# Joining the set-up to the first block and folding the first norm into its latents and queries

**Profiler page.** The page is one execution under the profiler, slowest core; times in us unless marked ns, Lnnn a source line. Parts: engine busy times, 40 slices in busy tenths (PEclk is TensorE's granted clock), DMA queues, the critical chain, the costliest instruction groups (busy, mean ns, idle before and its releaser), DMA issues.

```text
span 2003.8 us, 25161 instructions
## 1 busy us (share of the span) xinstructions
PE 1960.2 (98%) x9983; PEld 1601.6 (80%) x9983; DVE 941.2 (47%) x1632; ACT 706.0 (35%) x1131; POOL 745.2 (37%) x308
## 2 busy tenths in 40 slices
PE   6999999999999999999999999999999999999998
PEld 5878777788888877767888888878888888888886
DVE  3426775732225476775522333254655555233332
ACT  4444444543333355564222222232222232222221
POOL 2225222356664322214444444422222145444441
PEclk7999999999999999999999999989999999999999
DMA  5214122223333211112333333222222133333331
GB/s 149 66 53 116 47 59 53 53 69 96 97 104 108 84 53 54 57 40 80 99 95 95 95 95 95 84 73 74 59 58 64 43 85 105 95 95 95 95 95 53
DMA packets 267557, 159.62 MB, mean 80 GB/s; under 512 B 6089, under 2 KB 265393, under 8 KB 267442
## 3 DMA queue, kind: packets, MB, share of 16 engines
q1 hardware_dynamic: 267442, 158.02, 27.3%
HBM read 155.91 MB, written 2.10 MB: 79 GB/s over the span
## 4 chain that ended last, share of the span: by engine, by line
PE 93%; DVE 4%; ACT 1%; issue 1%; POOL 0%; ACTq 0%; DVEq 0%
PE bank L244 35%; PE bank L753 6%; PE bank L755 6%; PE bank L754 6%; PE bank L2270 3%; PE bank L2272 3%; PE bank L2271 3%; PE bank L2301 3%; PE bank L1623 3%; PE bank L601 2%; PE bank L1625 2%; PE bank L1624 2%; PE bank L603 2%; PE bank L602 2%; PE bank L924 1%; PE bank L1673 1%
## 5 line engine op out<-in xcount | busy, mean ns | idle before, releaser
L227 POOL TENSOR_TENSOR weight_lo<-weight_stage,weight_hi 128x1024 fp32r<-128x1024 f32 x303 | 744.8, 2464 | 1228.7 <-ACT weight_hi L217 1227.3
L217 ACT ACTIVATE weight_hi<-weight_stage 128x1024 fp32r<-128x1024 f32 x303 | 319.3, 1056 | 324.3 <-PE bank L244 256.5
L2021 DVE TENSOR_TENSOR x_t<-x_t,bank 128x512 f32<-128x512 f32 x128 | 82.3, 684 | 266.6 <-PE bank L244 266.6
L244 PE MATMUL bank<-hidden_hi,weight_lo 128*128 128x512 f32 x512 | 202.0, 395 | 0.0
L244 PE MATMUL bank<-hidden_lo,weight_hi 128*128 128x512 f32 x512 | 201.8, 394 | 0.0
L244 PE MATMUL bank<-hidden_hi,weight_hi 128*128 128x512 f32 x512 | 201.8, 394 | 0.0
L753 PE MATMUL bank<-a_hi,weight_lo 128*128 128x512 f32 (+1 forms) x464 | 196.9, 424 | 3.4 <-DVE a_lo L346 3.4
L244 PE MATMUL bank<-a_hi,weight_lo 128*128 128x512 f32 x512 | 199.8, 390 | 0.0
L244 PE MATMUL bank<-a_lo,weight_hi 128*128 128x512 f32 x512 | 199.4, 390 | 0.0
L244 PE MATMUL bank<-a_hi,weight_hi 128*128 128x512 f32 x512 | 199.3, 389 | 0.0
L755 PE MATMUL bank<-a_hi,weight_hi 128*128 128x512 f32 (+1 forms) x464 | 182.0, 392 | 0.0
(11 more groups left out here) (325 smaller groups left out, 3540.6 us busy)
## 6 DMA issues: line engine op xcount, KB each, us to landing
weight_stage<-in_mlp_w SPq DMA_DIRECT2D x128, 512.0 KB, 3.9
weight_stage<-in_w_in SPq DMA_DIRECT2D x57, 512.0 KB, 3.8
weight_stage<-in_hg_w_in SPq DMA_DIRECT2D x32, 512.0 KB, 4.0
weight_stage<-in_sb_w_qkv SPq DMA_DIRECT2D x24, 512.0 KB, 3.7
weight_stage<-in_w_mkv SPq DMA_DIRECT2D x8, 512.0 KB, 3.8
weight_stage<-in_w_out SPq DMA_DIRECT2D x8, 512.0 KB, 3.8
weight_stage<-in_sb_w_o SPq DMA_DIRECT2D x8, 512.0 KB, 3.7
weight_stage<-in_hg_w_o SPq DMA_DIRECT2D x8, 512.0 KB, 3.7
```

The costliest lines, as they stand in the source:

```text
L217: act.activation(self.hi[slot][:, :], self.stage[slot][:, :], ACT.Copy).then_inc(self.hi_done, 1)
L227: pool.tensor_tensor(self.lo[slot][:, :], self.stage[slot][:, :], self.hi[slot][:, :].bitcast(F32), ALU.subtract).then_inc(self.split_done, 1)
L244: last = pe.matmul(out, l, r, start=n == 0, stop=n == 3 * len(pairs) - 1)
L2021: dve.tensor_tensor(S.x[:, t, :], S.x[:, t, :], S.ps[4 + r % 2 * 2 + m][:, :], ALU.add).then_inc(added, 1)
```

**Timings so far.**

| what | value |
|---|---|
| time, median of 3 runs | 2009.83 us (2009.5 to 2011.51) |
| profiled execution, own time | 2005.85 us |
| its span in the profile | 2003.8 us |
| PE busy | 1960.2 us (98%) |
| VectorE (DVE) busy | 941.2 us (47%) |
| ACT busy | 706.0 us (35%) |
| POOL busy | 745.2 us (37%) |
| mean granted TensorE clock | 0.989 |
| ACT rounding of one weight unit (L217) | 1056 ns, 303 times |
| POOL low part of one weight unit (L227) | 2464 ns, 303 times |
| chain that ended last | PE 93%, DVE 4%, ACT 1%, issue 1% |

**Reference program.**

```python
def hybrid_layer(x, mem, cos, sin, norm_g, w_in, ...):
    h = rmsnorm(x, norm_g)                 # x: 512 tokens x 1024, f32
    proj = h @ w_in
    (q_lat, kv_lat, k_pe, c_b, c_c, c_u, q_mem, g_attn, g_conv, g_mem, r) = split_cols(proj, IN_SIZES)
    q = rmsnorm(q_lat, q_norm_g) @ w_uq    # 8 heads of 96
    kv = rmsnorm(kv_lat, kv_norm_g) @ w_ukv
    k = concat(k_nope, broadcast(k_pe))
    q = rope_tail(rmsnorm(q, q_head_g), cos, sin)
    k = rope_tail(rmsnorm(k, k_head_g), cos, sin)
    o_attn = attention(q, k, v) * silu(g_attn)
    o_conv = c_b * short_conv(c_c * c_u, conv_w, conv_b) * silu(g_conv)
    mq = rmsnorm(q_mem, mem_q_g); m_k = rmsnorm(m_k, mem_k_g)   # memory of 256 tokens
    o_mem = softmax(mq @ m_k) @ m_v * silu(g_mem)
    ...                                    # gated mix of the three, y @ w_out
    return x + y @ w_out
```

**Modification.** The set-up block is gone; its work opens the first block. x comes in four transfers of 256 columns each, the first ahead of the first weight unit, the other three ahead of units 1 to 3. TensorE transposes a tile, VectorE copies it out, ScalarE rounds x times gain (without the norm's factor) into the high part and squares x, VectorE makes the low part. The latents and the memory queries are computed from this unnormalised x, since a token's factor cancels in the norm that follows each of them: their root takes the epsilon times the token's mean square. The rotary key is multiplied by the factor, and its share of a key's sum of squares by the factor's square. The squares are added on VectorE (the gather) and summed once on TensorE behind the second latent. The root is by Newton steps on VectorE, no longer ScalarE's square root. Later, behind the memory's low parts, VectorE multiplies x by gain and factor (`apply_x`); ScalarE rounds it again among the memory's keys and values (`high_again`), and VectorE makes the low parts again beside the first two heads (`lower_again`), for the convolution, the gates and the mix. The small vectors now load behind x and the first four weight units.

```diff
-def setup(S, w, consts, norm):
-    ...
         def sync(sp):
+            g = w["norm_g"][0].rearrange("(c p) -> c p", p=P)
+            sp.dma_start(gain_rows, g).then_inc(S.loaded, 16)
+            sp.dma_start(S.const[:, :], consts[:, 0:K_LEVEL]).then_inc(S.loaded, 16)
+            for c in range(4):
+                sp.dma_start(x_tok[:, :, c * 256:(c + 1) * 256],
+                             w["x"][0, :, c * 256:(c + 1) * 256].rearrange("(i p) d -> p i d", p=P)).then_inc(x_loaded[c], 16)
+                if c == 0:
+                    W.load(sp, 0, LAG + 1)
+            W.load(sp, LAG + 1, LAG + RING)
+            sp.dma_start(pos_i, w["positions"]).then_inc(vec_loaded, 16)
+            ...
             sp.dma_start(mem_tok, w["mem"][0].rearrange("(i p) d -> p i d", p=P)).then_inc(mem_loaded, 16)
-            W.load(sp, 2 * RING, END + 2 * RING)
+            W.load(sp, LAG + RING, END + 2 * RING)
...
-            norm.pe_spread(pe)
-            whole(latent(0))
+            def turn_x(c):
+                if c % 2 == 0:
+                    pe.wait_ge(x_loaded[c // 2], 16)
+                if c >= 4:
+                    pe.wait_ge(copied_in, c - 2)
+                for i in range(NT):
+                    last = pe.transpose(S.ps[2 + c % 4][:, i * P:(i + 1) * P], x_tok[:, i, c * P:(c + 1) * P], S.eye)
+                last.then_inc(turned_in, 1)
+
+            pe.wait_ge(S.loaded, 32)
+            pe.transpose(S.ps[6][:, 0:ND], gain_rows, S.eye[0:ND, 0:ND]).then_inc(turned_in, 1)
+            for c in range(4):
+                turn_x(c)
+            for c, _ in enumerate(latent(0)):
+                if c + 4 < ND:
+                    turn_x(c + 4)
             whole(latent(1))
+            norm.pe_sums(pe)
+            pe.wait_ge(vec_loaded, 16 * VECTORS)
+            pe.transpose(S.ps[6][:, 0:P], rows, S.eye).then_inc(turned_in, 1)
+            pe.wait_ge(copied_in, ND + 2)
+            pe.matmul(S.ps[3][0:QK, :], S.ones[0:1, 0:1].to_broadcast([1, QK]), pos, start=True,
+                      stop=True).then_inc(turned_in, 1)
             latent_sums(3)
             whole(latent(2))
+            norm.pe_spread(pe)
             latent_sums(4)
...
             pe.wait_ge(lat_applied, 2)
+            pe.wait_ge(norm.spread_done, 2)
             sums("kpe", S.ps[4], HEADS * NT, rope)
...
-            norm.dve_apply(dve)
+            ...
+            for c in range(ND):
+                if c + 1 < ND:
+                    copy_x(c + 1)
+                lower_x(c)
+            for c in range(ND):
+                norm.gather(dve, c)
+            dve.wait_ge(vec_loaded, 16 * VECTORS)
+            dve.tensor_copy(pos, pos_i).then_inc(copied_in, 1)
+            norm.dve_root(dve)
+            dve.tensor_tensor(square_factor, norm.rstd, norm.rstd, ALU.mult).then_inc(copied_in, 1)
+            ...
+            kv_cols.root(dve, S.ps[4][:, 0:NT], KV_RANK, norm.eps)
+            dve.wait_ge(norm.spread_done, 1)
+            dve.tensor_copy(factor[:, :], norm.bank[:, :]).then_inc(norm.spread_done, 1)
             reduce(dve)
...
             lower_memory(ND - 1)
+            dve.wait_ge(mq_kept, MEM_HEADS)
+            for c in range(ND):
+                apply_x(c)
             dve.wait_ge(summed, SQ[("k", HEADS - 1)] + 1)
...
                 key_rope(h)
+                lower_again(2 * h)
+                lower_again(2 * h + 1)
+            for c in range(4, ND):
+                lower_again(c)
             dve.wait_ge(summed, SQ[("q", HEADS - 1)] + 1)
...
-            norm.act_root(act)
-            norm.act_high(act)
+            def split_x(c):
+                act.wait_ge(copied_in, c + 2)
+                act.activation(S.ahi[:, c, :], S.x[:, c, :], ACT.Copy,
+                               scale=norm.gain_column(c)).then_inc(norm.hi_done, 1)
+                act.activation(qh[:, c, :], S.x[:, c, :], ACT.Square).then_inc(norm.squared, 1)
+
+            def high_again(c):
+                act.wait_ge(x_applied, c + 1)
+                act.activation(S.ahi[:, c, :], S.alo_f[:, c, :], ACT.Copy).then_inc(norm.hi_done, 1)
+            for c in range(ND):
+                split_x(c)
+                if c in (0, 3, 5):
+                    W.high(act, (0, 3, 5).index(c))
+            W.high(act, 3)
             keep_latent(0)
-            sines(act)
             for n in range(1, 5):
                 keep_latent(n)
+            sines(act)
...
             for n in range(2 * MEM_HEADS):
                 keep_mem_kv(n)
+                if n < ND // 2:
+                    high_again(2 * n)
+                    high_again(2 * n + 1)
```

More of the change, by code:

```diff
@@ L521, in __init__ @@
         self.S, self.gain, self.bank, self.n = S, gain, bank, n
-        self.added, self.before = S.x_added, n * ND
+        self.added, self.before = S.x_added, (n - 1) * ND
+        self.sums = n * (ND - 1)
+        self.squares = S.scratch
+        self.tiles = (n + (n > 0)) * ND
         self.hi_done, self.squared, self.lo_done, self.gathered, self.summed, self.steps, self.spread_done = S.fold_sems
@@ L532, in act_tile @@
         act.activation(S.ahi[:, t, :], S.x[:, t, :], ACT.Copy, scale=self.gain_column(t)).then_inc(self.hi_done, 1)
-        act.activation(S.scratch[:, t, :], S.x[:, t, :], ACT.Square).then_inc(self.squared, 1)
+        act.activation(self.squares[:, t, :], S.x[:, t, :], ACT.Square).then_inc(self.squared, 1)
     def dve_tile(self, dve, t):
-        S, tiles, sums = self.S, self.n * ND, self.n * (ND - 1)
+        S, tiles = self.S, self.tiles
         dve.wait_ge(self.hi_done, tiles + t + 1)
@@ L540, in dve_tile, with gather @@
                                  op1=ALU.subtract).then_inc(self.lo_done, 1)
-        dve.wait_ge(self.squared, tiles + t + 1)
+        self.gather(dve, t)
+    def gather(self, dve, t):
+        S = self.S
+        dve.wait_ge(self.squared, self.n * ND + t + 1)
         if t >= 1:
             if t >= 2:
-                dve.wait_ge(self.gathered, sums + t - 1)
-            dve.tensor_tensor(S.scratch[:, 0, :], S.scratch[:, 0, :], S.scratch[:, t, :],
+                dve.wait_ge(self.gathered, self.sums + t - 1)
+            dve.tensor_tensor(self.squares[:, 0, :], self.squares[:, 0, :], self.squares[:, t, :],
                               ALU.add).then_inc(self.gathered, 1)
     def ready(self, pe, k):
-        pe.wait_ge(self.lo_done, self.n * ND + k + 1)
+        pe.wait_ge(self.lo_done, self.tiles + k + 1)
     def pe_sums(self, pe):
         S = self.S
-        pe.wait_ge(self.gathered, (self.n + 1) * (ND - 1))
+        pe.wait_ge(self.gathered, self.sums + ND - 1)
         for i in range(NT):
-            last = pe.matmul(self.bank[:, i:i + 1], S.scratch[:, 0, i * P:(i + 1) * P], S.ones[:, 0:1],
+            last = pe.matmul(self.bank[:, i:i + 1], self.squares[:, 0, i * P:(i + 1) * P], S.ones[:, 0:1],
                              start=True, stop=True)
@@ L639, in __init__, with root @@
         self.steps = S.sem(f"{name}_newton")
-    def root(self, dve, sums, width):
-        dve.tensor_scalar(self.mean, sums, 1.0 / width, EPS, ALU.mult, ALU.add).then_inc(self.steps, 1)
+    def root(self, dve, sums, width, eps=None):
+        if eps is None:
+            dve.tensor_scalar(self.mean, sums, 1.0 / width, EPS, ALU.mult, ALU.add).then_inc(self.steps, 1)
+        else:
+            n = self.n // NT
+            dve.scalar_tensor_tensor(out=self.mean.rearrange("p (h i) -> p h i", h=n),
+                                     in0=sums.rearrange("p (h i) -> p h i", h=n), scalar=1.0 / width,
+                                     in1=eps.unsqueeze(1).to_broadcast([P, n, NT]), op0=ALU.mult,
+                                     op1=ALU.add).then_inc(self.steps, 1)
         dve.wait_ge(self.steps, 1)
@@ L653, in spread, with first_block @@
         return last
-def first_block(S, w, norm, later):
+VECTORS = len(VEC_ROWS) + 2
+def first_block(S, w, consts, norm, later):
     nc, W = S.nc, S.W
@@ L673, in first_block @@
         lat, kpe = kv, cl_f[:, 3, :]
+        x_tok = flat(kv, 0, 8).rearrange("p (i d) -> p i d", i=NT)
+        rows, gain_rows, pos_i, pos = (ml_f[:, 0, 0:P], ml_f[0:ND, 1, 0:P], ml_f[0:1, 2, :].bitcast(I32),
+                                       mh_f[0:1, 0, :])
+        factor = S.kpe_sq
+        norm.squares = qh
         parts = ([chi[:, n, :] for n in range(4)] + [clo[:, n, :] for n in range(3)]
@@ L699, in first_block @@
         kh_cols, qh_cols = Columns(S, columns, "k_head", HEADS * NT), Columns(S, columns, "q_head", HEADS * NT)
-        rope_sum = columns(NT)
+        rope_sum, square_factor = columns(NT), columns(NT)
         bias, peak, total, inv = (columns(2 * DOUBLES + ITEMS) for _ in range(4))
@@ L716, in first_block @@
          conv_hi_done, conv_lo_done, gate_curved, gate_done, gated, gate_hi, gate_lo,
-         r_done, mixed, term, y_hi_done, y_lo_done) = (S.sem(f"first_{x}") for x in names)
```

(110 more changed lines are left out.)

4 lines of the change are left out of this document (2 added, 2 removed).

**Forecast.** Where the change acts, the prediction took TensorE to be waiting for a serial preparation, with nothing bound by matmuls. Its terms, -22.5 + 2.5 + 2.5 + 2 = -15.5 us, gave 1994.3 us, range 1987 to 2001.

**Outcome.** Run time stayed within half a per cent, down by 0.28%.

The changed kernel takes 2005.12 us (median of 10 runs, 2001.96 to 2006.94) against 2010.03 us before (10 runs, 2006.17 to 2013.86): a ratio of 0.9972, 95% interval 0.9962 to 0.9982. That is faster, by 4.9 us, where 15.5 us were forecast, and it lies above the forecast range.

A forecast was written before the change was run, and what follows sets the result against it.

The forecast's parts named there:

- Taking root, spread and normalisation off the serial opening: Opening up to the first latent's read-out: latent ends near 22 us instead of 44.60, 22.5 us earlier.
- Sums, spread and transposes between the latents: Between latents: sums, spread and vector transposes now stand there and give back 2 to 3 us, entered as 2.5.
- A low clock that reaches into the second latent: Second latent: a low clock grant reaching into it costs 2 to 3 us more, entered as 2.5.
- The eight multiplications: Normalising x again on VectorE: eight added multiplications fit in its 13.6 us wait.
- The eight subtractions: VectorE ahead of the first softmax, already busy 17.50 of 20 us: 8 x 0.68 = 5.4 us, 2 us stall.
- The way to the other side: Latents, keys, first softmax delayed; TensorE idles, loses clock at several places, giving all back: 2014 us; slower 0.03.

**Why the size of the gain was wrong.**

The direction was right: the kernel got faster, as forecast. The size was not: 4.9 us (ratio 0.9972) instead of 15.5. The main cause is the second preparation of x, by which x is normalised, rounded and subtracted once more for the later products. Eight subtractions with both inputs in SBUF run on VectorE beside GpSimd's weight splits ahead of the first softmax; they take 15.07 us instead of the 5.4 that I counted for them, TensorE waits 5.2 us for the softmax and then runs at a mean granted clock of 0.66 for ten microseconds. The changed kernel's lead over the kernel before, read off an instruction that both share, falls by 8.0 us there (8.5 in a second trace). I had charged 2 us for it, 6 us too little, where the forecast as a whole was 10.6 us off. The other two misses are smaller or less certain: the opening won 18.1 or 21.2 us (by which trace of the kernel before it is measured) for 22.5, and the way from there to the softmax gave back 10.4 us for 5. With the whole second preparation left out the kernel took 1996.95 us against 2005.0, 8 us less, and nothing of the lead was lost there. With nothing changed but one operand of those subtractions, from PSUM instead of SBUF (which leaves out the true low parts), they took 4.97 us, the wait was 0.8 us, the lead fell by 1.0 us, and the kernel took 2000.08 us (0.9947 against 0.9978 of the kernel before). That is 5 us less by the medians and 6 by the ratios, so the hold-up by GpSimd is most of the 8 us. Whether the other 2 to 3 us are there at all stays open: the intervals of these two kernels (0.9923 to 0.9952 and 0.9932 to 0.9962) overlap, and no run took multiplications, roundings and the clock apart.

Point by point, in the order of the prediction:

- **Taking root, spread and normalisation off the serial opening wins 22.5 us at the first latent.** The mechanism held, the term was too large: 18.1 us against the first trace of the kernel before, from which the forecast was read. A second trace of that kernel, whose set-up took 3.1 us longer, makes it 21.2. The latent came at 26.50 us, 4.5 later than the 22 of the forecast. The first quarter of x was there as forecast (first transpose at 5.42 us, 5 forecast). The second wasn't considered: it is issued behind the first weight unit, and TensorE waited 3.2 us for it, to 10.63 us. At the end the last two low parts took 2.92 us together where most others took about 0.75 each, with GpSimd splitting weights beside them (one split from 20.25 to 23.04 us).
- **Sums, spread and transposes between the latents give back 2 to 3 us.** They gave back 3.1: the sums and the transposes stood on TensorE from 34.00 to 36.17 us, and the spread for 0.9 us more. What the term left out is the gather: seven additions that VectorE has to finish before the sums. They took 9.78 us, 0.69 for most but 2.85 for the longest, again beside GpSimd's weight splits, and TensorE waited 1.7 us for them.
- **A low clock that reaches into the second latent costs 2 to 3 us.** One such stretch was counted where there were several. The mean granted clock was 0.83 in 20 to 30 us and in 70 to 80 us, 0.87 in 30 to 40 us, and 0.64 and 0.85 in 120 to 140 us. In the old kernel it was low mostly in the set-up (0.50 and 0.53 in 20 to 40 us), ahead of the first product or just behind it, and later only in 130 to 140 us (0.66), behind the same wait as here. Between the first latent and the end of the memory's values the lead went from 18.1 to 7.7 us; the sums, the spread and the gather's wait explain 4.8 of these 10.4, and the rest goes with the stretches of low clock. That last step is read from the traces alone; no run changed the clock, and the lead at the end of the query heads varied between 7.4 and 11.3 us over six traces that open in the same way.
- **The eight multiplications fit in VectorE's wait of 13.6 us.** They did, though they took 9.58 us and not about 6, with two of GpSimd's weight splits beside them; 6.1 us of wait were left.
- **The eight subtractions, 5.4 us, fall where VectorE is already busy; "I count 2 us of stall".** This step failed, and it carries the most. The place was named correctly, ahead of the first softmax where VectorE was already busy for 17.50 of 20 us. The duration was taken from a row in which GpSimd was idle (0.68 us). The kernel before had the warning in its own trace: a rotation step of 32x512 with both inputs in SBUF took 2.86 us there, and a root step of 128x32 2.32 us, between 160 and 190 us:

```profile
163.52 2.86 DVE L1144 TENSOR_TENSOR q_heads<-q_heads,cos 32x512 f32<-32x512 f32 x1
...
179.96 2.32 DVE L1555 SCALAR_TENSOR_TENSOR first_columns<-first_columns 128x32 f32<-128x32 f32 x1
...
190.83 0.69 DVE L1157 TENSOR_REDUCE first_columns<-bank 128x1 f32<-128x512 f32 x1 [2.39 <-PE bank L924]
```

A good part of that "17.50 busy" was being held up, and added work had to be charged at that rate: 15.07 us for the eight, where one beside a weight split takes 2.9. The rotation step ahead of the second head cost 1.3 us more (2.00 in place of 0.68). Against them stood 2.4 us that VectorE had waited there (last row), and 6.9 us that the queries' root saved by coming after most of GpSimd's burst (2.5 us in place of 9.4). So of a lead of 7.7 us 0.4 was left at the first score maximum (190.43 against 190.83 us), and behind it, at the low clock, -0.3.
- **The way to the other side**, that delayed low parts give all back at several places, was half true. The lead was given back at more than one place, all of it against the short first trace of the kernel before (18.1 us to -0.3) and 19.0 of 21.2 us against the second. But the largest loss, 8.0 us, was at a single one, and the kernel did not become slower: 2005.12 us and not 2014.

The Trainium skill, page "SBUF — State Buffer", section "Who interferes with whom", states that a VectorE instruction with two SBUF inputs contends with a GpSimd instruction that reads SBUF. It calls the shared port pair an exclusive lock, and says that the order of issue decides who blocks. It also states that a VectorE instruction with at most one SBUF input, outside the two-port modes, does not contend. The traces agree: a 0.68 us subtraction took up to 2.9 us beside weight splits of 2.56 to 2.86 us, and 0.68 to 0.69 us when one input came from PSUM. By that rule the stretch should have been priced as VectorE and GpSimd taking turns.

Moving the whole second split ahead of the first rotation, where GpSimd is idle, did not help (2008.62 us, 0.9995): seven of the subtractions took 0.69 us, but they waited for ScalarE between the query heads, and TensorE then waited 7.5 us for the first rotated keys. Moving only the last four behind the first two score maxima took 2000.78 us (0.9955) at the full computation: there they took 0.69 us each, after GpSimd's burst, and TensorE's wait was 2.4 us.

**What to carry to other kernels.**

Price an operation that is to be added by rows from the stretch where it will run, not by its fastest row: look there for the same kind of operands, and for what the other engine is doing. Where the two take turns, each added operation costs about one operation of the other engine. A lead won at the start is worth only what is left at the last place where the critical engine waits, so follow it along an instruction that both kernels share until it stops changing. Work moved "behind" something needs a gap in every engine that it passes through, and its order against what waits for it next matters more than the engine's total idle time.

**What the runs showed of the hardware.**

- A subtraction of 128x512 on VectorE took 0.68 us alone and 2.9 us at most beside GpSimd's weight splits when both inputs lay in SBUF (8 of them: 15.07 us, the last two of them after GpSimd was done), and 0.68 to 0.69 us each when one came from PSUM (8 of them: 4.97 us of busy time, as they overlap a little). A short operation is held up for about as long: a step of 128x32 took 2.3 us in place of 0.2.
- The hold-up falls mostly on VectorE: GpSimd's weight split took 2464 ns on average before and 2474 after, and 2563 to 2863 ns in the crowded stretch, where a subtraction went from 0.68 to 2.9 us.
- A difference of 3.1 us between two executions of the kernel before arose in its first 25 us, and 3.0 us of it were there at the end. Two groups of four transposes in the set-up took 0.64 us in the short execution and 1.09 us in the long one. In the long one the record of the granted clock reads 1.00 from 10 to 50 us, though 1.09 us is what such a group took at a recorded 0.50 in the other: over a trace's first microseconds this record has to be checked against durations.
